# Transposes of the recurrence's block inverse on VectorE in 32x32 blocks instead of as TensorE products

### Which function is being tuned?

```python
def rwkv_scan(S0, r, w, k, v, kk, a):
    def step(S, inp):
        r_t, w_t, k_t, v_t, kk_t, a_t = inp
        sa = jnp.einsum('bhvk,bhk->bhv', S, kk_t)
        S = S * w_t[:, :, None, :] - sa[..., None] * (kk_t * a_t)[:, :, None, :] + v_t[..., None] * k_t[:, :, None, :]
        y = jnp.einsum('bhvk,bhk->bhv', S, r_t)
        return S, y
    ...
    S, ys = lax.scan(step, S0, xs)
    return S, jnp.swapaxes(ys, 0, 1)
```

### What does the change do?

At levels 1 to 4 the transposed product on TensorE and its masked copy are left out. VectorE instead writes TT from TL, once TL has its new block, in three operations of 32x32 block transposes: one for the matrices of `u` = 0 (128 partitions x 256), and two for those of `u` = 1 (64 partitions x 256 each), which read the one half of the rows and write the other. Up to level 4 a matrix has nonzero values in its two diagonal 32x32 blocks only. The product stays at level 5. Two semaphores are merged into another to make room for the new one.

```diff
@@ tensor
             def r_x(hp, b, lv):
                 pe.wait_ge(s["ru_ok"], nth(hp, b, lv, LV - 1))
                 if lv > 1:
-                    pe.wait_ge(s["rxt_ok"], nth(hp, b, lv - 1, LV - 1))
+                    pe.wait_ge(s["tr_own"], nth(hp, b, lv - 1, LV - 2))
...
-            def r_xt(hp, b, lv):
-                m = 2 * hp + b
-                if lv == 1:
-                    pe.wait_ge(s["rg_ok"], m + 1)
-                if lv == LV - 1:
-                    pe.wait_ge(s["ru_ok"], nth(hp, b, lv, LV - 1))
-                    pe.wait_ge(s["rxt_ok"], nth(hp, b, lv - 1, LV - 1))
+            def r_xt(hp, b):
+                pe.wait_ge(s["ru_ok"], nth(hp, b, LV - 1, LV - 1))
+                pe.wait_ge(s["tr_own"], nth(hp, b, LV - 2, LV - 2))
...
                     if hp:
                         r_step(hp - 1, c + 1)
-                    r_xt(hp, 0, lv)
                     if lv < LV - 1:
                         r_x(hp, 1, lv)
+                    else:
+                        r_xt(hp, 0)
                     if hp:
                         r_step(hp - 1, c + 2)
-                    r_xt(hp, 1, lv)
+                    if lv == LV - 1:
+                        r_xt(hp, 1)
@@ vector
-            def r_xt_in(hp, b, lv):
-                dve.wait_ge(s["rxt_ps"], nth(hp, b, lv, LV - 1))
-                dve.copy_predicated(TT[:, b], lm(lv, 1, 2 * JB), ps[:, 4 * b + 2, :].rearrange("p (h t) -> p h t", t=CH)).then_inc(s["rxt_ok"], 1)
+            def r_transpose(hp, b, lv):
+                dve.wait_ge(s["rx_ok"], nth(hp, b, lv, LV - 2))
+                flat = lambda ap, u: ap[:, b, JB * u:JB * (u + 1), :].rearrange("p j t -> p (j t)")
+                dve.transpose(flat(TT, 0), flat(TL, 0))
+                for e in range(2):
+                    last = dve.transpose(flat(TT, 1)[row(e)], flat(TL, 1)[row(1 - e)])
+                last.then_inc(s["tr_own"], 1)
+
+            def r_xt_in(hp, b):
+                dve.wait_ge(s["rxt_ps"], 2 * hp + b + 1)
+                dve.copy_predicated(TT[:, b], lm(LV - 1, 1, 2 * JB), ps[:, 4 * b + 2, :].rearrange("p (h t) -> p h t", t=CH)).then_inc(s["rxt_ok"], 1)
...
-                    r_xt_in(hp, 0, lv)
+                    if lv < LV - 1:
+                        r_transpose(hp, 0, lv)
+                    else:
+                        r_xt_in(hp, 0)
+                    if hp and lv == LV - 1:
+                        r_stepped(hp - 1, c + 2)
                     if lv < LV - 1:
                         r_x_in(hp, 1, lv)
-                    if hp:
-                        r_stepped(hp - 1, c + 2)
-                    r_xt_in(hp, 1, lv)
+                        if hp:
+                            r_stepped(hp - 1, c + 2)
+                        r_transpose(hp, 1, lv)
+                    else:
+                        r_xt_in(hp, 1)
```

More of the change, by code:

```diff
@@ L61 @@
 ARENA = 20 * W + KB * W + HP * W1 + 15504
-SEMS = """consts vecs_in lora_in shift_in pad_zero x0 x1 x2 x3 sumsq ms_ok std_ok h_ok hT_ps hT_ok vec_ps vec_ok w0 w1 w2 p_ps p_ok
+SEMS = """vecs_in lora_in shift_in pad_zero x0 x1 x2 x3 sumsq ms_ok std_ok h_ok hT_ps hT_ok vec_ps vec_ok w0 w1 w2 p_ps p_ok
 shT_ps shT_ok prev_ok dve mixed lora_act lora_ps gates_ok kk_sq kk_ps kk_ms kk_std bonus_in bonus_ps exps scaled
@@ L68 @@
 rra_ps re_ok rs_ps rs_ok ryl_ps ryl_ok rsc_ps rsb_ok ryy_ps ry_ok sf_ps sf_ok
-sa_pe sa_act sa_dve r_dve r_act r_pe
-sv_out sv_in st_in pool sr_ok sy_out sy_in st_out
+sa_pe sa_act sa_dve tr_own r_dve r_act r_pe
+sv_out sv_in pool sr_ok sy_out sy_in st_out
 ln_ok fs_pe fs_dve fs_act f_mean f_yc f_sq f_var f_std f_gate f_sc f_mx wo_in x2_in g_in g_ps g_x2 g_lg
@@ L404, in _ @@
         def _(sp):
-            sp.dma_start(table[:, :], i["c_table"]).then_inc(s["consts"], 16)
+            sp.dma_start(table[:, :], i["c_table"]).then_inc(s["vecs_in"], 16)
             def load_x(t):
@@ L501, in _ @@
             for vh in range(2):
-                sp.dma_start(sst[vh * HD:(vh + 1) * HD], states(i["state_rwkv"], vh)).then_inc(s["st_in"], 16)
+                sp.dma_start(sst[vh * HD:(vh + 1) * HD], states(i["state_rwkv"], vh)).then_inc(s["sv_in"], 16)
             def load_wo(b):
@@ L639, in _ @@
         def _(pe):
-            pe.wait_ge(s["consts"], 16)
-            pe.wait_ge(s["vecs_in"], 16 * len(VECS))
+            pe.wait_ge(s["vecs_in"], 16 + 16 * len(VECS))
             nv = sum(VEC_ROWS)
@@ L948, in r_m @@
                 pe.wait_ge(s["rg_ok"], m + 1)
-                pe.wait_ge(s["rxt_ok"], nth(hp, b, LV - 1, LV - 1))
+                pe.wait_ge(s["rxt_ok"], m + 1)
                 for j in range(JB):
@@ L2414, in _ @@
             pool.wait_ge(s["mixed"], 14)
-            pool.wait_ge(s["sv_in"], 16 * 2 * DB)
-            pool.wait_ge(s["st_in"], 32)
+            pool.wait_ge(s["sv_in"], 16 * 2 * DB + 32)
             pool.wait_ge(s["blk_done"], HP)
```

### Where does the old version spend its time?

One profiled execution on the slowest core, in us unless ns is written; L12 is line 12 of the kernel. 1 busy time (PEld: TensorE's weight loads), 2 busy tenths in 40 slices (PEclk: granted clock), 3 DMA queues, 4 the chain that ended last, 5 costly groups with the idle time before them and its releaser, 6 DMA issues.

```text
span 1330.5 us, 27754 instructions
## 1 busy us (share of the span) xinstructions
PE 1216.0 (91%) x12416; PEld 881.2 (66%) x12416; DVE 470.9 (35%) x889; ACT 364.2 (27%) x742; POOL 289.0 (22%) x171
## 2 busy tenths in 40 slices
PE   6999999988998878878799999499999999999995
PEld 4666666555666777666644555388888788887784
DVE  4102665276655665646433111601001110110133
ACT  3103555534452432524223112110001101011052
POOL 0000000011101799996000000112111121112203
PEclk9999999989999989999999999589999999999998
DMA  6412100010103000021314111858888778888983
GB/s 210 113 33 68 31 17 17 16 36 20 33 19 46 20 4 4 3 51 38 131 20 155 77 63 64 303 183 274 271 291 292 251 249 275 284 291 272 314 323 130
DMA packets 97202, 176.15 MB, mean 132 GB/s; under 512 B 20402, under 2 KB 42349, under 8 KB 96692
## 3 DMA queue, kind: packets, MB, share of 16 engines
q1 hardware_dynamic: 88548, 152.04, 33.8%
q0 software_dynamic: 8544, 22.51, 6.5%
HBM read 148.89 MB, written 29.06 MB: 134 GB/s over the span
## 4 chain that ended last, share of the span: by engine, by line
PE 86%; DVE 7%; issue 3%; ACT 3%; DMA 1%; SPq 0%; POOLq 0%; POOL 0%; DVEq 0%; ACTq 0%
PE ps L1254 21%; PE ps L673 20%; PE ps L1273 9%; PE ps L1142 8%; PE ps L943 3%; PE ps L1279 2%; PE ps L931 1%; PE ps L920 1%; PE ps L1216 1%; PE ps L752 1%; PE ps L776 1%; PE ps L765 1%; PE ps L1235 1%; PE ps L711 1%; PE ps L1241 1%
## 5 line engine op out<-in xcount | busy, mean ns | idle before, releaser
L673 PE MATMUL ps<-arena 128*128 128x355 f32 x960 | 299.1, 468 | 1.9 <-issue 1.8
L1254 PE MATMUL ps<-arena 128*128 128x160 f32 x2048 | 284.5, 302 | 0.6 <-issue 0.6
L1254 PEld LDWEIGHTS ps<-arena 128*128 128x128 f32 x2048 | 280.4, 191 | 6.9 <-issue 6.9
L673 PEld LDWEIGHTS ps<-arena 128*128 128x128 f32 x960 | 180.8, 191 | 107.3 <-issue 10.7
L1142 PE MATMUL ps<-arena 128*128 128x512 f32 x256 | 115.0, 597 | 0.7 <-DVE arena L2066 0.7
L1273 PE MATMUL ps<-arena 128*128 128x512 f32 x256 | 114.6, 600 | 0.7 <-DVE arena L2241 0.7
L2462 POOL DMA_INDIRECT arena<-h_dram,idxA x16 | 16.1, 1005 | 441.6 <-DVE idxB L2272 233.4
L2241 DVE TENSOR_TENSOR arena<-arena,ps 128x160 f32<-128x160 f32 x64 | 20.6, 322 | 253.4 <-ACT arena L1696 253.4
L1696 ACT ACTIVATE arena<-ps 128x160 f32<-128x160 f32 x64 | 19.4, 304 | 326.4 <-PE ps L1254 326.4
L2402 POOL TENSOR_TENSOR arena<-arena 128x1024 f32<-128x1024 f32 x4 | 11.4, 2854 | 350.6 <-DVE arena L1880 350.6
L1142 PEld LDWEIGHTS ps<-arena 128*128 128x128 f32 x256 | 47.5, 191 | 55.7 <-issue 54.0
(11 more groups left out here) (393 smaller groups left out, 1722.0 us busy)
## 6 DMA issues: line engine op xcount, KB each, us to landing
arena<-in_w_exp_gate SPq DMA_DIRECT2D x16, 2048.0 KB, 12.0
arena<-in_w_exp_up SPq DMA_DIRECT2D x16, 2048.0 KB, 17.1
arena<-in_w_exp_down SPq DMA_DIRECT2D x16, 2048.0 KB, 21.6
arena<-in_w_in SPq DMA_DIRECT2D x16, 512.0 KB, 3.8
arena<-in_x_prompt SPq DMA_DIRECT2D x9, 512.0 KB, 4.2
x_dram<-arena SPq DMA_DIRECT2D x9, 512.0 KB, 3.6
h_dram<-arena SPq DMA_DIRECT2D x8, 512.0 KB, 2.6
out_y_prompt<-arena SPq DMA_DIRECT2D x8, 512.0 KB, 2.8
```

The source lines that it names most:

```text
L673: last = pe.matmul(ps[:, q % 2, 0:m], wr[:, n % 3, k, :], hT[:, k, a:a + m], start=(k == 0), stop=(k == KB - 1))
L1254: last = pe.matmul(ps[:, 3 + f % 2, n * CAP:(n + 1) * CAP], w[a][:, k, f * P:(f + 1) * P], xgT[:, a, k, :], start=(k == 0), stop=(k == KB ...
```

### How long did it take before?

| | |
|---|---|
| Time, median of 3 runs | 1341.64 us (1341.29 to 1343.85) |
| Profiled execution, its own time | 1332.41 us |
| Span of its trace | 1330.5 us |
| TensorE products busy | 1216.0 us (91%), 12416 instructions |
| VectorE busy | 470.9 us (35%), 889 instructions |
| ScalarE busy | 364.2 us (27%) |
| GpSimd busy | 289.0 us (22%) |
| Chain that ended last | PE 86%, DVE 7%, issue 3%, ACT 3% |
| Levels of the four head pairs | from about 437, 489, 549 and 613 us |

### What was expected?

TensorE was taken to set the pace in the recurrence stage. Sixteen levels gaining 0.3 to 0.5 us each give 5 to 8 us, taken as 6 us, so 1335.5 us was expected, range 1328.5 to 1343.5 us.

### Faster or slower?

Slower: a run takes 0.83% more time than it did.

The kernel became slower: 1354.80 us (1349.73 to 1360.84, 6 runs) against 1342.74 us before (1339.41 to 1347.64, 6 runs), a ratio of 1.0083 with a 95% interval of 1.0059 to 1.0106. The profiled execution took 1360.84 us, with a span of 1359.0 us, and is the longest of its six, while the profiled execution of the kernel before, at 1332.41 us, is shorter than all six of its times; so stages are compared here by their own length and not by the span.

What follows compares the result with a forecast made beforehand.

Steps and rivals of the forecast that it cites:

- The removal of the products: Recurrence levels 1 to 4: 32 of 40 transposed products leave TensorE, worth 36 us at most, 2 us of a level.
- The size of a group: VectorE, levels 1 to 4: three transposes take 1.0 to 1.1 us where a masked copy's 0.62 us stood.
- The loop from level to level: Recurrence: two products, two masked copies and one group take about 4.1 us against TensorE's 4.6; a plain level gains 0.4.
- takes most back: Levels with recurrence steps and normalization: VectorE's share rises by 0.8 us a level and cancels most of the gain.
- The way to the other side: Recurrence levels: transposes at half a copy's rate, 1.8 us a group, total 1348 us; chance of slower by over 0.2%: 0.17.

### Why was the prediction wrong?

The forecast was 1335.5 us, faster by 6 us; measured were 1354.80 us against 1342.74 us, a ratio of 1.0083 (1.0059 to 1.0106).

**The main cause.** At levels 1 to 4 the change puts three transposes for each half, 1.38 us until the next operation starts, into VectorE's queue, and whatever VectorE is to do next waits for them: the other half's masked copy, on which the next product U depends, the serial recurrence step of the head pair before, and the normalization piece, both of which TensorE's queue stands behind. With the transposes left out and TensorE's work as after the change, the levels of the four head pairs took 105.3 us instead of 137.7 us (122.0 us before the change), and the kernel 1328.54 us, a ratio of 0.9889. So the 32 groups cost 32.4 us, more than the 16.7 us that the levels gain when products and masked copies go. About half of that cost is their order. With the same operations, only both masked copies moved ahead of the groups and, in head pairs 2 and 3, the groups moved behind the next recurrence step and normalization piece, the levels took 119.4 us and the kernel was faster than before, 1336.75 us against 1345.90 us (0.9925). The other 14.1 us are there in the best order that was run. With two transposes in a group instead of three, which compute other values, the levels took 117.3 us in the order of the change.

**The removal of the products: right.** TensorE was said to be rid of 32 of 40 products and of at most 36 us; its busy time on them fell from 45.5 to 9.8 us, 35.7 us. That most of it would not reach the end came true as well: none of it did.

**The size of a group: too small.** It was estimated at 1.0 to 1.1 us from a masked copy of 439 ns, with 0.1 us taken off for each operation queued behind another. A transpose takes 436 or 440 ns, as the copy does, but in a group they start 0.45 us apart, with no overlap, and the group holds VectorE for 1.38 us, 0.28 to 0.38 us more than estimated. Across 32 groups that is 9 to 12 us by itself, more than the gain that was forecast. What didn't hold was the 0.1 us taken off, and only for the transposes that read the one half of the rows and write the other: with the two of them made one that stays in its rows, transposes started 0.35 us apart at 0.43 us, and the group was over after 0.68 us. The Trainium skill, in "VectorE: DVE Perf Modes" under the section on the TRN2 errata, gives (N + 151)/0.96 ns for an fp32 add of N elements; an estimate by that page is 424 ns for N = 256, near the measured 436. The same section says that the latency of SBUF sources shows between instructions. The trace doesn't bear that out as the reason here, since the transposes that stay in their rows read SBUF too and overlap by 0.08 us.

**The loop from level to level: the step that failed.** The prediction reckoned a bare loop of 4.1 us, two products, two masked copies and one group, against 4.6 us of TensorE's order, and took 0.3 to 0.5 us of gain for all sixteen levels alike. It put the second group and what VectorE has queued behind the groups at nothing in that loop. The plainest level (head pair 0, third to fourth) took 5.61 us after the change instead of 4.42: two masked copies and two groups fill VectorE for 4.29 us, and a scaling for 1.32 us more, so VectorE's queue sets the level and not the loop. With the products left on TensorE beside the transposes, and TensorE at full clock there, the same level took 5.63 us. In the two levels ahead of it, where TensorE has 2.0 us of other products, the gain was 0.1 us each and not 0.3 to 0.5.

In the other pairs TensorE's in-order queue waits for what stands behind the groups. In pair 1 it waited 9.1 us for recurrence steps, and for none before the change. In pairs 2 and 3 it waited 5.1 and 6.4 us for them, and a piece of the normalizations stands between product U of the second half and product X of the first and waits for VectorE too. In a level of pair 2 the piece starts 4.58 us after the first masked copy instead of 3.35 us, and the level takes 9.43 us instead of 6.82 us. The prediction said that in such levels VectorE "takes most back"; it took back more than was there. Moving the group off the place that the prediction named, between the two halves' copies, gave 8.7 us of the levels back and brought the kernel level with before (1344.92 us, ratio 1.0001), but only 0.7 us in pair 2 and 1.8 us in pair 3. Moving the groups of these two pairs behind the recurrence step and the normalization piece gave 9.9 us more; how this divides between step and piece isn't shown.

**TensorE's clock: not thought of.** In the levels of pairs 2 and 3 the granted clock fell from 0.97 and 0.96 to 0.78 and 0.82, where TensorE now waited for VectorE, and the product behind the normalization piece took 2.05 us at the lower clock instead of 1.10 us. The Trainium skill, in "TensorE: Matmul & The Clock Gate" under "Part 1: The HAM clock gate", says that the throttled clock is the default state, which activity releases; the trace agrees, as the granted clock fell where TensorE's idle time rose from 3.8 and 4.8 to 11.1 and 12.4 us. The total of idle time alone doesn't order the runs, though: pair 2 had 0.95 with 8.3 us idle once the groups stood behind the pieces, and 0.89 with 6.5 us idle with no transposes. The lower clock is a consequence that adds to the loss and not its root: with the products left on TensorE beside the transposes, the clock of the levels of pair 0 was 0.98 as before, and they took the same 27.3 us as after the change, not 25.8; the whole kernel took 1353.15 us. A filler product in the waits of pairs 2 and 3 brought the clock to 0.95 and 0.96, and they still took 38.6 and 38.2 us. How the loss in these two pairs divides stays partly open, since the filler delayed other levels: in the one level of pair 2, 1.39 of the 2.61 us lost came back with the clock, and the other 1.22 us are the later start of the piece. The order of the groups carries both parts, as the clock returned to 0.95 and 0.90 by the reordering alone.

**The way to the other side** was named, with a transpose at half the rate of a copy: 1.8 us for a group and 1348 us. That didn't happen, as a transpose takes as long as the copy. The kernel landed on that side, 6.8 us beyond even this price, with groups of 1.38 us and the queue behind them.

The trace of the profiled execution also starts the first level 3.7 us later after the change (440.8 against 437.1 us). The other kernels, which are the same up to there, start it between 435.2 and 440.9 us, so this isn't put down to the change.

### What carries over to other kernels?

When work moves from a full engine to one with idle time, its price is set by its place in the receiving queue as well as by its length. Add up the receiving engine's whole queue for one round of the loop, and list what stands directly behind it there, and what in the giving engine's own in-order queue waits for that. Put the new work behind everything that another engine is about to need, and in front only of its own consumer; here this turned a ratio to before of 1.0083 into 0.9925, with not one operation changed. And when a full engine gets waits, look at its granted clock too, for part of what it saves can be lost in it.

### What did the runs show of the hardware that was not expected?

- A 32x32 block transpose on VectorE in fp32 costs 440 ns for 64 partitions x 256 and 436 ns for 128 x 256, so an exchange of the two halves of rows, which needs two operations of 64 partitions, costs twice and more: a group with it held VectorE for 1.38 us, one with a single 128 x 256 in its place for 0.68 us. With one operation in place of two the levels took 117.3 us instead of 137.7 us (TT then holds other values).
- Two transposes of 128 x 256 that stay in their rows start 0.35 us apart at a duration of 0.43 us. A transpose that reads the one half of the rows and writes the other starts only 0.45 us after the one before it, at 0.44 us, and so doesn't overlap with it. In the kernel before it is the same with masked copies out of PSUM of that size: four of 128 x 256 take 1.43 us together, while two of 64 x 256 that exchange the rows start 0.46 us apart. So it goes with the rows and not with the memory read; whether with the half count or with the exchange isn't shown.
- The Trainium skill, in "VectorE: DVE Perf Modes" under "Rules for kernel authors", calls the VectorE transpose the fastest for 32x32 blocks; here 1.38 us of VectorE for one half's matrices stand against 1.1 us of TensorE and 0.74 us of masked copy, so the trace agrees if the two engines' times are added, and not for VectorE alone.
- TensorE's granted clock is sensitive to waits that another engine's order makes: in the levels of pair 2 it was 0.78 after the change, 0.83 with both copies first and 0.95 with the groups behind the pieces, for the same products.
